# A two-layer decoder trunk: one more down-projection square in seven products, three low parts by transfers from HBM, and two small moves

### What is the reference?

```python
def conv_ffn(h, w_up, conv_w, conv_b, w_down):
    u = h @ w_up                                   # 2048 -> 2 x 5632
    c = u.shape[-1]
    u = lax.conv_general_dilated(u, conv_w[:, None, :].astype(u.dtype), window_strides=(1,),
                                 padding=[(CONV_WIDTH - 1, 0)],
                                 dimension_numbers=('NWC', 'WIO', 'NWC'),
                                 feature_group_count=c) + conv_b
    gate, val = jnp.split(u, 2, axis=-1)
    return (jax.nn.silu(gate) * val) @ w_down      # 5632 -> 2048

def reference(x, ...):
    h = x
    for i in range(DEPTH):
        y = rmsnorm(h, ln_mix[i])
        if i % N_MIXERS == 0:
            h = h + diff_attention(y, ...)
        else:
            h = h + dilated_attention(y, ...)
        h = h + conv_ffn(rmsnorm(h, ln_ffn[i]), f_w_up[i], f_conv_w[i], f_conv_b[i], f_w_down[i])
    return h
```

### What was edited?

In the first down pass there are five plain chunks ahead and seven squares in seven products, where there were six of each. In both layers' first pass chunks 2, 3 and 4 have their low part made by a transfer. All such transfers now read the raw weights from HBM again, as two transfers per chunk, instead of the raw slot; ScalarE writes the negated part before the high one; the raw slot is free once the high part is made. In the heads of layer 1 one more step of attention, which copies queries and keys, goes ahead of the split on VectorE. At the start the ln_mix gains are transposed as soon as their own transfer is in, and the ln_ffn gains with the other constants.

```diff
-DOWN_BY_DMA = ()
+DOWN_BY_DMA = (2, 3, 4)
...
-DOWN_ENTRIES = [(what, p, j) for p, form in enumerate(((6, (2, 2, 3, 3, 2, 3)), (3, (3, 2, 2, 3, 3, 2, 3)))) for what, j in down_pass(*form)]
+DOWN_ENTRIES = [(what, p, j) for p, form in enumerate(((5, (2, 2, 3, 2, 3, 2, 3)), (3, (3, 2, 2, 3, 3, 2, 3)))) for what, j in down_pass(*form)]
...
+B_AHEAD = (0, B_STEPS[0], B_STEPS[1] + 1)
...
-                engine.wait_ge(lo_added[n % 2], 16 * (n // 2 + 1))
+                engine.wait_ge(lo_added[n % 3], 32 * (n // 3 + 1))
...
+        def raw_read(engine, c):
+
+            if by_dma(c):
+                engine.wait_ge(hi_ready, c + 1)
+            else:
+                at_least(engine, lo_ready, lows(c))
...
             def free_slot(c):
 
-                lo_made(sp, c - SLOTS)
+                raw_read(sp, c - SLOTS)
...
                         pool.wait_ge(lo_negated, n + 1)
-                        pool.dma_start(w_lo[:, c % SLOTS, :], w_raw[:, c % SLOTS, :],
-                                       accum_op=ALU.add).then_inc(lo_added[n % 2], 16)
+                        for tiles, cols in zip((slice(1, 3), slice(0, 4, 3)), weights):
+                            pool.dma_start(tiles_of(w_lo, c % SLOTS)[:, tiles, :], cols,
+                                           accum_op=ALU.add).then_inc(lo_added[n % 3], 16)
...
-                nc.scalar.activation(w_hi[:, slot, cols], w_raw[:, slot, cols], ACT.Copy).then_inc(hi_ready, 1)
                 if by_dma(c):
                     nc.scalar.activation(w_lo[:, slot, :], w_raw[:, slot, :], ACT.Copy, scale=-1.0).then_inc(lo_negated, 1)
+                nc.scalar.activation(w_hi[:, slot, cols], w_raw[:, slot, cols], ACT.Copy).then_inc(hi_ready, 1)
...
-            for i, g in enumerate((ln_mix, ln_ffn)):
-                act.dma_start(t_gain[32 * i:32 * (i + 1), :], g.rearrange("l (k e) -> (l k) e", e=P)).then_inc(gain_in, 16)
+            act.dma_start(t_gain[0:G_FFN, :], ln_mix.rearrange("l (k e) -> (l k) e", e=P)).then_inc(mix_gain_in, 16)
+            act.dma_start(t_gain[G_FFN:G_AQ, :], ln_ffn.rearrange("l (k e) -> (l k) e", e=P)).then_inc(ffn_gain_in, 16)
...
             def add_weights(c, to):
 
                 dve.wait_ge(w_in[c % SLOTS], landed(c))
-                lo_made(dve, to - SLOTS)
+                raw_read(dve, to - SLOTS)
                 sum_tiles(c, to)
...
-                    if h > 0 and e in (0, B_STEPS[1] + 1):
+                    if h > 0 and e in B_AHEAD:
                         b_attend(e, h - 1, B_STEPS, 4 * odd)
...
-            nc.vector.tensor_copy(gains[:, 0:G_AQ], psum[:, 0, 0:G_AQ]).then_inc(gains_ready, 1)
+            nc.vector.tensor_copy(gains[:, 0:G_FFN], psum[:, 0, 0:G_FFN]).then_inc(gains_ready, 1)
...
-            pe.wait_ge(gain_in, 16 * 2)
-            pe.transpose(psum[:, 0, 0:G_AQ], t_gain[0:G_AQ, :], ident[0:G_AQ, 0:G_AQ]).then_inc(pe_setup, 1)
+            pe.wait_ge(mix_gain_in, 16)
+            pe.transpose(psum[:, 0, 0:G_FFN], t_gain[0:G_FFN, :], ident[0:G_FFN, 0:G_FFN]).then_inc(pe_setup, 1)
```

More of the change, by code:

```diff
@@ L363, in trunk @@
         (
-            ident_in, onehot_in, rel_in, lam_in, gain_in, small_gain_in, conv_in
+            ident_in, onehot_in, rel_in, lam_in, mix_gain_in, ffn_gain_in, small_gain_in, conv_in
         ) = (sem(n) for n in (
-            "ident_in", "onehot_in", "rel_in", "lam_in", "gain_in", "small_gain_in",
+            "ident_in", "onehot_in", "rel_in", "lam_in", "mix_gain_in", "ffn_gain_in", "small_gain_in",
             "conv_in"))
@@ L378, in trunk @@
         sum_ready, lo_negated = sem("w_sum_ready"), sem("w_lo_negated")
-        lo_added = [sem(f"w_lo_added{i}") for i in range(2)]
+        lo_added = [sem(f"w_lo_added{i}") for i in range(3)]
         mix_ready, mix_hi, mix_lo = sem("mix_ready"), sem("mix_hi"), sem("mix_lo")
@@ L463, in lo_made, with weights_up, weights_down @@
                 n = DMA_LOWS.index(c)
-                engine.wait_ge(lo_added[n % 2], 16 * (n // 2 + 1))
+                engine.wait_ge(lo_added[n % 3], 32 * (n // 3 + 1))
             else:
                 at_least(engine, lo_ready, lows(c))
+        def raw_read(engine, c):
[3 more added lines that the diff above has]
+                at_least(engine, lo_ready, lows(c))
+        def weights_up(layer, t, j):
+            rows = f_w_up[layer, 256 * j:256 * (j + 1), :].rearrange("(k p) c -> p k c", p=P)
+            return [rows[:, :, at:at + F][:, :, bass.ts(t, 512)] for at in (0, F)]
+        def weights_down(layer, p, j):
+            rows = f_w_down[layer, 256 * j:256 * (j + 1), 1024 * p:1024 * (p + 1)].rearrange("(k p) c -> p k c", p=P)
+            return [rows[:, :, at:at + 512] for at in (0, 512)]
         def chunk_used(engine, c):
@@ L552, in load_up_block @@
                     free_slot(c + e)
-                    rows = f_w_up[layer, 256 * j:256 * (j + 1), :].rearrange("(k p) c -> p k c", p=P)
                     dst = tiles_of(w_raw, slot)
-                    sp.dma_start(dst[:, 1:3, :], rows[:, :, 0:F][:, :, bass.ts(t, 512)]).then_inc(w_in[slot], 16)
-                    sp.dma_start(dst[:, 0::3, :], rows[:, :, F:2 * F][:, :, bass.ts(t, 512)]).then_inc(w_in[slot], 16)
+                    for tiles, cols in zip((slice(1, 3), slice(0, 4, 3)), weights_up(layer, t, j)):
+                        sp.dma_start(dst[:, tiles, :], cols).then_inc(w_in[slot], 16)
             def load_ffn(layer):
@@ L567, in load_ffn @@
                     free_slot(c + e)
-                    rows = f_w_down[layer, 256 * j:256 * (j + 1), 1024 * p:1024 * (p + 1)].rearrange(
-                        "(k p) c -> p k c", p=P)
                     dst = tiles_of(w_raw, slot)
-                    sp.dma_start(dst[:, 1:3, :], rows[:, :, 0:512]).then_inc(w_in[slot], 16)
-                    sp.dma_start(dst[:, 0::3, :], rows[:, :, 512:1024]).then_inc(w_in[slot], 16)
+                    for tiles, cols in zip((slice(1, 3), slice(0, 4, 3)), weights_down(layer, p, j)):
+                        sp.dma_start(dst[:, tiles, :], cols).then_inc(w_in[slot], 16)
             for p in range(A_PAIRS):
@@ L627, in add_lows @@
                     if UP0[layer] <= c < DN0[layer] + DOWN:
+                        if up_entry(c) is not None:
+                            t = max(t for t in range(UP_BLOCKS) if UP_FIRST[t] <= up_entry(c))
+                            weights = weights_up(layer, t, UP_ENTRIES[t][up_entry(c) - UP_FIRST[t]][1])
+                        else:
+                            weights = weights_down(layer, *DOWN_ENTRIES[down_entry(c)][1:])
                         pool.wait_ge(lo_negated, n + 1)
-                        pool.dma_start(w_lo[:, c % SLOTS, :], w_raw[:, c % SLOTS, :],
-                                       accum_op=ALU.add).then_inc(lo_added[n % 2], 16)
+                        for tiles, cols in zip((slice(1, 3), slice(0, 4, 3)), weights):
+                            pool.dma_start(tiles_of(w_lo, c % SLOTS)[:, tiles, :], cols,
+                                           accum_op=ALU.add).then_inc(lo_added[n % 3], 16)
             pool.wait_ge(a_row_in, 16)
@@ L1815, in b_head @@
                             mix_low(2)
-                    elif e not in (0, B_STEPS[1] + 1):
+                    elif e not in B_AHEAD:
                         b_attend(e, h - 1, B_STEPS, 4 * odd)
@@ L1829, in take_consts @@
                 dve.wait_ge(pe_setup, 3)
-                nc.vector.tensor_copy(gains[:, G_AQ:], psum[:, 2, 8 * FB:8 * FB + GAINS - G_AQ])
+                nc.vector.tensor_copy(gains[:, G_FFN:], psum[:, 2, 8 * FB + G_FFN:8 * FB + GAINS])
                 for layer in range(2):
@@ L2403, in make_consts @@
             def make_consts():
+                pe.wait_ge(ffn_gain_in, 16)
                 pe.wait_ge(small_gain_in, 16 * 5)
@@ L2410, in make_consts @@
                     pe.transpose(psum[:, 2 + i // 4, at:at + 2 * FB], t_conv[0:2 * FB, i, :], ident[0:2 * FB, 0:2 * FB])
-                pe.matmul(psum[:, 2, 8 * FB:8 * FB + GAINS - G_AQ], t_gain[0:GAINS, :], ident[0:GAINS, G_AQ:GAINS],
-                          start=True, stop=True).then_inc(pe_setup, 1)
+                pe.transpose(psum[:, 2, 8 * FB:8 * FB + GAINS], t_gain[0:GAINS, :], ident[0:GAINS, 0:GAINS]).then_inc(pe_setup, 1)
             def keep_busy(turns):
```

### What does the profiler show before the change?

The page is one execution under the profiler, slowest core; times in us unless marked ns, Lnnn a source line. Parts: engine busy times, 40 slices in busy tenths (PEclk is TensorE's granted clock), DMA queues, the critical chain, the costliest instruction groups (busy, mean ns, idle before and its releaser), DMA issues.

```text
span 2476.7 us, 29131 instructions
## 1 busy us (share of the span) xinstructions
PE 2470.1 (100%) x11379; PEld 2056.9 (83%) x11379; DVE 2194.3 (89%) x2421; ACT 1482.3 (60%) x1446; POOL 44.3 (2%) x54
## 2 busy tenths in 40 slices
PE   9999999999999999999999999999999999999999
PEld 8888888888888888888888888888888888888887
DVE  7888867999999999988888888886699999999998
ACT  6565655767666665566555555555576666756554
POOL 1000000000000000000000000000000000000000
PEclk9999999999999999999999999999999999999999
DMA  8555455767676655575556666655476766755754
GB/s 285 195 187 188 153 188 171 222 209 230 204 243 198 226 182 204 189 237 172 163 162 184 194 184 203 173 172 185 136 247 196 246 211 204 236 187 192 248 170 161
DMA packets 359402, 491.24 MB, mean 198 GB/s; under 512 B 20005, under 2 KB 200437, under 8 KB 356832
## 3 DMA queue, kind: packets, MB, share of 16 engines
q1 hardware_dynamic: 355024, 465.64, 57.4%
q0 software_dynamic: 4000, 23.63, 4.4%
q10 hardware_dynamic: 240, 0.10, 0.0%
HBM read 468.31 MB, written 3.68 MB: 191 GB/s over the span
## 4 chain that ended last, share of the span: by engine, by line
PE 87%; DVE 6%; DMA 2%; ACT 2%; SPq 1%; issue 1%; ACTq 0%; DVEq 0%
PE psum L2092 44%; PE psum L2096 22%; PE psum L1942 5%; PE psum L1933 5%; PE psum L1934 5%; DVE w_lo L1160 2%; PE psum L2195 1%; PE psum L2322 1%; DVE w_lo L1152 1%; SPq L530 1%; DMA w_raw<-in_a_w_qkv 1%; DMA w_raw<-in_b_w_qkv 1%; DVE w_raw L1178 1%; PE psum L2294 0%; PE psum L2320 0%
## 5 line engine op out<-in xcount | busy, mean ns | idle before, releaser
L2092 PE MATMUL psum<-w_hi,xT 128*128 128x512 f32 x4376 | 1099.5, 391 | 0.0
L2092 PEld LDWEIGHTS psum<-w_hi,xT 128*128 128x128 f32 x4376 | 818.2, 188 | 168.3
L673 ACT ACTIVATE w_hi<-w_raw 128x2048 fp32r<-128x2048 f32 (+1 forms) x350 | 631.3, 1810 | 394.0 <-PE psum L2096 255.8
L1152 DVE TENSOR_TENSOR w_lo<-w_raw,w_hi 128x2048 fp32r<-128x2048 f32 (+1 forms) x332 | 704.8, 2144 | 56.3 <-ACT w_hi L673 56.0
L2096 PE MATMUL psum<-w_lo,xT 128*128 128x512 f32 x2188 | 575.7, 389 | 0.1
L2096 PEld LDWEIGHTS psum<-w_lo,xT 128*128 128x128 f32 x2188 | 410.5, 188 | 86.3 <-DVE w_lo L1152 1.0
L1160 DVE TENSOR_TENSOR w_lo<-w_raw,w_hi 128x2048 fp32r<-128x2048 f32 (+1 forms) x182 | 387.0, 2157 | 53.9 <-ACT w_hi L686 53.8
L686 ACT ACTIVATE w_hi<-w_raw 128x2048 fp32r<-128x2048 f32 (+1 forms) x182 | 327.0, 1813 | 139.9 <-DMA w_raw<-in_b_w_qkv 53.5
L2092 PE MATMUL psum<-w_hi,mixT 128*128 128x512 f32 x1056 | 282.4, 389 | 0.0
L1933 PE MATMUL psum<-w_hi,xT 128*128 128x512 f32 x624 | 245.0, 393 | 0.0
L1934 PE MATMUL psum<-w_hi,xT 128*128 128x512 f32 x624 | 243.1, 390 | 0.0
(11 more groups left out here) (203 smaller groups left out, 1797.5 us busy)
## 6 DMA issues: line engine op xcount, KB each, us to landing
w_raw<-in_f_w_up SPq DMA_DIRECT2D x352, 512.0 KB, 5.1
w_raw<-in_f_w_down SPq DMA_DIRECT2D x176, 512.0 KB, 5.1
w_raw<-in_b_w_qkv SPq DMA_DIRECT2D x192, 256.0 KB, 4.1
w_raw<-in_a_w_qkv SPq DMA_DIRECT2D x132, 256.0 KB, 5.1
w_raw<-in_b_w_qkv SPq DMA_DIRECT2D x256, 128.0 KB, 2.9
w_lo<-w_raw POOLq DMA_DIRECT2D x18, 1024.0 KB, 7.0
w_raw<-in_a_w_o SPq DMA_DIRECT2D x16, 1024.0 KB, 5.2
w_raw<-in_b_w_qkv SPq DMA_DIRECT2D x32, 512.0 KB, 6.6
```

What stands on the lines that cost most here:

```text
L673: nc.scalar.activation(w_hi[:, slot, cols], w_raw[:, slot, cols], ACT.Copy).then_inc(hi_ready, 1)
L1152: nc.vector.tensor_tensor(w_lo[:, slot, cols], w_raw[:, slot, cols], w_hi[:, slot, cols], ALU.subtract).then_inc(lo_ready, 1)
L2092: pe.matmul(o, x[:, h, P * m:P * (m + 1)], hi, start=start and h == 0, stop=False)
```

### How long did it take before?

| | |
|---|---|
| median of 3 runs | 2479.34 us (2478.32 to 2480.76) |
| profiled execution | 2478.46 us, span 2476.7 us |
| TensorE matmul (PE) | 2470.1 us busy, 11379 instructions |
| TensorE weight load (PEld) | 2056.9 us busy |
| VectorE (DVE) | 2194.3 us busy, 89% |
| ScalarE (ACT) | 1482.3 us busy, 60% |
| GpSimd (POOL) | 44.3 us busy |
| HBM read | 468.31 MB |
| granted TensorE clock | 1.0 |

### What was predicted before the run?

The prediction took TensorE's matmuls to bound the kernel where the change acts, with VectorE the next limit. From 2479.34 us it took 1.35 us for matmuls and 0.28 us at the start: 2477.7 us, range 2475.2 to 2480.8.

### What happened to the run time?

Run time went up by 0.74%.

The changed kernel takes 2497.86 us (median of 4 runs, 2496.85 to 2499.0) against 2478.83 us before, a ratio of 1.0074 with a 95% interval of 1.0062 to 1.0087. It is about 19 us slower; 2477.7 us was forecast, 1.6 us less than before, and the range ended at 2480.8 us.

A forecast was written before the change was run, and what follows sets the result against it.

The forecast's parts named there:

- all but the removed matmuls lies beside the path: Around the first down pass: work changes on VectorE, ScalarE and transfers were counted as costing TensorE nothing.
- what each engine gains and loses in busy time: Per layer: VectorE loses 6.5 us of lows and gains about as much; ScalarE gains three negated copies of 1.81 us.
- TensorE would not notice these chunks: Chunks with low parts by transfer: high copies come 1.8 us later, covered by four slots and 5.4 us per plain chunk.
- The rival of the prediction: Second down pass's first fast square: TensorE waits 3.1 us more per layer, 2483.9 us; slower by over 0.2% given 0.07.
- Keys' copy: Heads of layer 1: the copy goes earlier in VectorE's order, but TensorE is not waiting there; counted as nothing.
- the ln_mix move: At the start: transposing the gains after waiting for ln_mix alone should remove 0.28 us of idle time.
- low parts by transfer from HBM: In the down projection: low transfers read HBM and the raw slot comes free sooner; placed beside the path, no saving counted.
- The saving of 1.4 us by the seventh square: First down pass: one more seven-product square per layer removes 3 x 2 matmuls, 1.35 us in all.

### Why was the prediction wrong?

**The main cause.** The first down pass now has five plain squares ahead, so its seven-product pairs begin at squares 5, 7, 9, 12, 14, 17 and 19, where it was 6, 8, 10, 13, 16 and 18. TensorE now stops behind those that begin at squares 5, 7, 17 and 19. A pair's "sum" entry, two entries behind its "one", still needs the activations of that odd square, the second of its block. The activations are split into high and low parts in blocks of two squares (4 and 5, 6 and 7, ...), and from the third block on only two buffers take turns. At the blocks where TensorE now stops, the old form left two or three entries between the last use of a buffer and the first use of its next content; the new one leaves a single entry, and at three of the four in each layer this is a "one" of 9 matmuls, 9 x 0.227 = 2.0 us (at the fourth, the first of the second pass, the combining of the first pass stands ahead of the split). Elsewhere a single plain square of 24 matmuls is room enough: the old form had one in its first pass, the new one has one behind the pair of square 9, and TensorE stops at neither. The split takes 1.06 us on ScalarE and 1.22 us on VectorE, and stands in VectorE's list behind the subtraction of a chunk. So TensorE stopped for the low part of the activations eight times, 14.1 us in all at the weight loads. With four buffers and the split ordered before its first use, and the same work on every engine, the kernel took 2484.74 us, 13.1 us less than the changed kernel; with the old form of the pass alone put back it took 2478.68 us, the time of before.

The Trainium skill, page "Perfetto Trace Analysis", section "Optimization Strategy", says that the same gap repeating on the engine that should be saturated can mean that there isn't enough room for the next tile (buffer count, tile sizes). The trace agrees in the eight gaps, but more buffers alone gave 2497.77 us, nothing: the place of the split in the order had to move as well. With the split one entry earlier and two buffers the waits for the activations fell from 14.1 to 5.1 us, but the combining of the first pass came behind a split and held TensorE for 8.0 us; the kernel took 2501.63 us.

**The step that failed** is the sentence that all but the removed matmuls lies beside the path. I added up what each engine gains and loses in busy time (and that was right: VectorE 2193.6 against 2194.3 us) and looked at the four slots of the weights, but not at when the other ring, that of the activations, comes free under the new order of entries. Busy time says nothing of that. What the runs showed in its place: the split of the activations lies on TensorE's path, and its eight waits make 14.1 us.

**The rest of the loss.** The low part of the third chunk by transfer landed late once in each layer: 4.4 us of waits. The prediction had said that TensorE would not notice these chunks, but had asked this of the high copies and the slots, not of the transfer's landing. Behind the stops the granted clock fell to means of 0.91 (890 to 910 us), 0.99 and 0.93 (2290 to 2330 us), which is 20 x (0.09 + 0.01 + 0.07) = 3.4 us. Together, as an estimate, 14.1 + 4.4 + 3.4 - 1.4 for the removed matmuls = 20.5 us, against 19.8 us between the spans of the two profiles.

**The rival of the prediction**, that the combining of the first pass comes too near to the second pass, held in kind. VectorE ended it at 994.4 us, where TensorE ended the pass, and the split for the second pass's first block stood behind it. It was one stop of about 1 us in each layer, at the first square of the second pass and not at its first fast square. With four buffers, early splits and no low parts by transfer in the down projection, such stops were still 2.3 us.

**What the prediction had right.** Keys' copy, the ln_mix move and the low parts by transfer from HBM are together worth nothing that can be measured: with the old form of the pass and all these kept, the ratio to before was 0.9998 (0.9989 to 1.0008). The transpose of the gains came 0.12 us earlier, not 0.28, since the transposes of x ahead of it came later in that execution. The saving of 1.4 us by the seventh square was never seen as such: with both kinds of wait taken away, but VectorE making all low parts of the down projection, the kernel took 2481.8 us, 1.0007 of before (0.9997 to 1.0017), since VectorE's mixes and the combining were late by 4.8 us in all.

**What stays open.** That the third low part is late because the next loads of weights are issued beside it (it landed 11.9 us after its issue instead of 9.3) is read from the traces; no run took the loads away. Four buffers with fewer low parts by transfer, which might keep the 1.4 us, weren't tried, nor was an order of seven squares in seven products that leaves a longer entry at the four places, nor the split earlier with two buffers but behind the combining.

### What carries over to other kernels?

When a change reorders work, list for every ring, the small ones too, the entry that last reads a buffer and the entry that first needs its next content, before and after; here one square's shift cut that distance from three entries (45 matmuls) to one (9 matmuls) and cost more than ten times what the removed matmuls could give. An engine with an in-order list can make a transfer or a split late without being busy: look at what stands ahead of the late instruction and what that waits for. More buffers and an earlier place in the order are two conditions: here more buffers alone gave nothing, and the earlier place alone won at one wait what it lost at another.

### What did the runs show of the hardware?

A short stop of TensorE can cost more than its own length. In the changed kernel the 16 matmuls after a stop of 1.82 us in the second layer took 5.54 us, where after the other seven stops for the activations they took 3.92 to 3.94 us:

```profile
2308.69 5.54 PE L2111 MATMUL psum<-w_hi,xT 128*128 128x512 f32 x16 [1.82 <-DVE xT L1610]
```

By the stretches of the same trace the granted clock from 2310 to 2315 us was 0.71, a mean of the full 2.4 GHz and of 1.2 GHz, and 1.00 again from 2315 us on:

```profile
2310.00:2315.00 5.00, 5.00 (x18) 3.92 (x17) 4.97 (x4) 0.00 (x0) 0.00 (x0) 0.71 0.09 11
2315.00:2320.00 5.00, 5.00 (x24) 4.14 (x23) 2.59 (x3) 3.10 (x3) 0.00 (x0) 1.00 0.93 316
```

Not every such stop is followed by a lower clock: after the stop of 1.82 us that ended at 927.91 us the 16 matmuls took 3.92 us, and after one of 2.23 us that ended at 2296.37 us 3.93 us.
